# A hybrid encoder trunk on eight cores: the weight array's rows get 11,520 bytes of padding in device memory

### What is the reference?

```python
for layer in range(DEPTH):
    hn = rms_norm(h, norm_g[layer])
    i = layer // 2
    if layer % 2 == 0:
        z = hn @ w_in_ab[i]                      # 4096 x 8704
        q, k, v, gate_a, u_b, gate_b = jnp.split(z, AB_SPLITS, axis=-1)
        y_a = window_attention(q, k, v, rel_bias, attn_sinks[i]) * jax.nn.silu(gate_a)
        y_b = multiscale_pool(u_b, w_pool[i], pool_scale[i]) * jax.nn.silu(gate_b)
        h = h + jnp.concatenate([y_a, y_b], axis=-1) @ w_out_ab[i]      # 4096 x 4096
    else:
        z = hn @ w_in_c[i]                       # 4096 x 12288
        val, glu_gate, gate_c = jnp.split(z, 3, axis=-1)
        y_c = conformer_conv(val, glu_gate, dw_w[i], dw_b[i], ln_g[i], ln_b[i]) * jax.nn.silu(gate_c)
        h = h + y_c @ w_out_c[i]                 # 4096 x 4096
return rms_norm(h, final_norm_g)[:, N_META:]
```

### What does the change do?

The host array becomes two-dimensional: the 460 chunks of a partition stay side by side, and 2880 float32 of zeros (11,520 bytes) follow them, so that a partition's run starts 3,779,840 bytes behind the one before. Each transfer reads the same 128 rows of 32 KB (8 KB for the last four); the padding itself is never read. The place of partition p's run within 32,768 bytes was the same for every p, and is now 11,520 x p modulo 32,768 behind that of partition 0, which is different for each of the 128.

```diff
+PAD = 2880
...
                 sp.dma_start(raw[:, c % RING:c % RING + n, :].rearrange("p n w -> p (n w)"),
-                             wstream[:, c:c + n, :].rearrange("p n w -> p (n w)")).then_inc(raw_full[c % RING], 16)
+                             wstream[:, CH * c:CH * c + CH * n]).then_inc(raw_full[c % RING], 16)
...
-    wstream = np.stack([parts[name][NCH[name] * k + j] for name, k, j in streamed()], 1)
+    wstream = np.zeros((P, CHUNKS * CH + PAD), np.float32)
+    for c, (name, k, j) in enumerate(streamed()):
+        wstream[:, CH * c:CH * c + CH] = parts[name][NCH[name] * k + j]
```

### Where does the old version spend its time?

One profiled execution on the slowest core, in us unless ns is written; L12 is line 12 of the kernel. 1 busy time (PEld: TensorE's weight loads), 2 busy tenths in 40 slices (PEclk: granted clock), 3 DMA queues, 4 the chain that ended last, 5 costly groups with the idle time before them and its releaser, 6 DMA issues.

```text
span 1436.0 us, 9842 instructions; the slowest of 8 cores (1428.6 to 1436.0 us)
## 1 busy us (share of the span) xinstructions
PE 1016.1 (71%) x4600; PEld 367.8 (26%) x4600; DVE 191.1 (13%) x250; ACT 60.5 (4%) x113; POOL 0.5 (0%) x6
## 2 busy tenths in 40 slices
PE   4889999987767776766777776666757754544554
PEld 3445455332222222222222222222214310111111
DVE  6340000621000000001005004022050100000000
ACT  3000000221000000000000000000000000000000
POOL 0000000000000000000000000000000000000000
PEclk9778888799988889889888888987776677766766
DMA  9999999999999999999999999999999999999996
GB/s 297 337 339 343 343 341 344 341 343 339 348 345 343 347 346 348 342 345 344 345 347 346 343 345 345 347 341 344 350 337 340 350 345 342 345 348 346 342 348 229
DMA packets 19376, 488.25 MB, mean 340 GB/s; under 512 B 2436, under 2 KB 2564, under 8 KB 4232
## 3 DMA queue, kind: packets, MB, share of 16 engines
q1 hardware_dynamic: 18432, 486.29, 98.2%
q10 hardware_dynamic: 904, 1.34, 0.3%
HBM read 487.10 MB, written 0.52 MB: 340 GB/s over the span
## 4 chain that ended last, share of the span: by engine, by line
DMA 69%; PE 30%; SPq 1%; ACT 0%; issue 0%; DVE 0%; ACTq 0%
DMA raw<-w_stream 69%; PE ps L345 24%; PE ps L447 2%; PE ps L449 1%; PE ps L450 1%; PE ps L466 1%; SPq L299 0%; SPq L303 0%; PE ps L387 0%; PE ps L400 0%; ACT logits L856 0%; PE ps L413 0%; PE ps L429 0%; ACT L856 0%; PE ps L414 0%
## 5 line engine op out<-in xcount | busy, mean ns | idle before, releaser
L345 PE MATMUL ps<-raw,own 128*64 128x512 f32 (+1 forms) x2304 | 580.5, 744 | 225.7 <-DMA raw<-w_stream 223.3
L345 PEld LDWEIGHTS ps<-raw,own 128*64 128x64 f32 (+1 forms) x2304 | 169.0, 158 | 606.6 <-issue 401.3
L345 PE MATMUL ps<-raw,work 128*64 128x512 f32 x800 | 210.8, 685 | 73.1 <-DMA raw<-w_stream 73.1
L345 PE MATMUL ps<-raw,q 128*32 128x512 f32 x512 | 93.0, 891 | 93.5 <-DMA raw<-w_stream 93.5
L345 PEld LDWEIGHTS ps<-raw,work 128*64 128x64 f32 x800 | 65.6, 156 | 210.1 <-issue 152.2
L345 PEld LDWEIGHTS ps<-raw,q 128*32 128x32 f32 x512 | 20.8, 155 | 164.0 <-DMA raw<-w_stream 97.8
L742 DVE SCALAR_TENSOR_TENSOR work<-ps,root,work 128x512 f32<-128x512 f32 x4 | 3.0, 750 | 284.4 <-ACT work L898 284.4
L753 DVE TENSOR_TENSOR work<-work,cols 128x3968 f32<-128x3968 f32 x8 | 34.3, 4292 | 43.3 <-ACT work L804 43.1
L447 PE MATMUL ps<-work,raw 128*128 128x208 f32 x128 | 34.4, 400 | 4.0 <-DMA raw<-w_stream 4.0
L755 DVE TENSOR_REDUCE work<-work 128x128 f32<-128x3968 f32 x8 | 34.3, 4286 | 0.3
L447 PEld LDWEIGHTS ps<-work,raw 128*128 128x128 f32 x128 | 27.5, 226 | 15.3 <-issue 10.1
(11 more groups left out here) (115 smaller groups left out, 276.8 us busy)
## 6 DMA issues: line engine op xcount, KB each, us to landing
raw<-w_stream SPq DMA_DIRECT2D x114, 4096.0 KB, 27.9
raw<-w_stream SPq DMA_DIRECT2D x4, 1024.0 KB, 27.2
work<-x_t SPq DMA_DIRECT2D x8, 416.0 KB, 11.9
cols<-cols_in ACTq DMA_DIRECT2D x1, 568.0 KB, 19.5
out_t<-bias SPq DMA_DIRECT2D x2, 256.0 KB, 2.2
mats<-mats_in ACTq DMA_DIRECT2D x1, 256.0 KB, 11.9
cols<-cols_in ACTq DMA_DIRECT2D x1, 256.0 KB, 13.1
oh<-one_hot ACTq DMA_DIRECT2D x1, 198.5 KB, 6.2
```

The costliest lines, as they stand in the source:

```text
L345: mm = nc.tensor.matmul(ps[rows * s:rows * s + rows, bank, :], stationary(kb, s), w, start=kb == 0 and onto is None, stop=kb == k_blocks - 1)
```

### How fast was the old version?

| | before |
|---|---|
| time, median of 3 runs | 1438.68 us (1437.24 to 1439.08) |
| the profiled execution: its own time, and its span | 1437.78 us, 1436.0 us |
| spans of the 8 cores | 1428.6 to 1436.0 us |
| PE (TensorE matmul) busy | 1016.1 us, 71% |
| VectorE, ScalarE busy | 191.1 us, 60.5 us |
| moved by the DMA engines of the slowest core | 488.25 MB, mean 340 GB/s |
| read from device memory | 487.10 MB |
| weight transfers | 114 of 4096 KB, 4 of 1024 KB |

### What was expected?

The prediction took the weight stream to bound the kernel until 1427 us, with 9 us of small work after. From zero to a few microseconds gained it took off about 2 us, forecasting 1437 us, range 1420 to 1448.

### What happened to the run time?

About level: a run takes 0.19% more time than it did.

The changed kernel took 1439.29 us (median, 1438.1 to 1443.24) against 1436.95 us (1435.08 to 1439.08) of the kernel before, measured beside it: 12 runs of each, ratio 1.0019 with an interval of 1.0012 to 1.0027. That is 2.3 us slower, outside the noise of that comparison.

A forecast was written before the change was run, and what follows sets the result against it.

The forecast's parts named there:

- the weight stream sets the end: First microseconds to 1427 us: the weight stream bounds the kernel; 9 us of small work follow, untouched by the change.
- only the time of a packet could change: Weight stream: no packet, byte, issue or wait is added or removed, so only a 32 KB packet's time can move the end.
- more than two transfers are always in flight: Weight queue: a transfer takes 27.9 us, 4.19 MB at 345 GB/s is 12.2 us, so engines never wait for an issue.
- streams which start at like addresses drift apart by themselves: Weight stream: 32 KB streams starting together at like addresses drift apart, so most of any collision cost is already absent.
- the sum is zero to a few microseconds gained: 342 GB/s stretch: a rise to 346 would give back 4 us; about 2 us taken off, for 1437 us.
- odd multiples of 256 bytes might cost 1% of each packet: Rows in memory: extra pieces cost 14 us over 1390 us, for 1452 us; slower by over 0.2% had chance 0.24.
- like places collide all the time and evenly: Whole weight stream: parting places takes 1.5% off every packet, for 1417 us; faster by over 0.2% had chance 0.36.

### Why was the prediction wrong, point by point?

The main cause of the measured outcome, no gain: the rows of the kernel before, whose partitions lie 115 blocks of 32 KB apart, were already clear of the collision that padding can remove. Partitions at the same place within 32 KB ran at 338 GB/s and 1446 us when they were 129 blocks apart, and at 99 GB/s and 4960 us when they were 128 apart (4 MiB). Padding of 11,520 bytes took the 128-block layout to 336 GB/s and 1453 us, so the remedy works, but on a fault that this kernel did not have: its 115 blocks gave 340 GB/s, and no other placement tried was faster. That 115, like 129, is clear because it is odd is a guess from two numbers, as no even distance but 128 was run. A small rest of collisions hidden behind another limit of the stream isn't excluded either; removing it would gain nothing here.

- That the weight stream sets the end, and that only the time of a packet could change: right. Packets, bytes and the queue's fill are the same after (18432, 486.29 MB, 98.3%). The last chunk lands at 1427.7 us and 9.1 us of work follow, after 1427.2 and 8.8 us before. That more than two transfers are always in flight does not follow: a transfer takes 27.9 us from issue to landing at the median, and 4 MB at 345 GB/s take 12.2 us, which makes 2.3 in flight on the average and not at every moment. That the DMA engines don't wait for an issue is carried by their share of 1.00 in the long stretches. The Trainium skill, page "HBM Reference", section "Specifications (TRN2)", puts a core's share with both cores of a pair streaming at about 358 GB/s. The 345 GB/s of the long stretches are 96% of it; no run here streamed on one core of a pair alone, so whether the memory's share is the limit isn't shown.
- That streams which start at like addresses drift apart by themselves: wrong, though the forecast of little change came out. With a pitch of 4 MiB they stayed in each other's way for the whole 4960 us. Their rate stays low from one end to the other, at 77 to 128 GB/s in every slice of 124 us. The steady rate of the kernel before was no evidence of drift; it is that of rows which do not collide to begin with. The forecast of little change came out for another reason than the one given, which is luck.
- That the sum is zero to a few microseconds gained, of which 2 us were taken off, for 1437 us: this step failed. It let the 342 GB/s of the early stretch (36 to 400 us) rise to 346. That stretch showed 343 on core 7 and stayed at 342 on core 0, and later the rate of core 0 fell from 346 to 347 down to 344. The early stretch is the slower one in every layout that doesn't collide, whatever the addresses: 336 GB/s against 339 to 341 later with the array moved as a whole, 337 against 339 to 340 with 12,288 bytes of padding, 340 against 343 to 344 at 129 blocks (slowest core of each). In place of 2 us gained the comparison gave 2.3 us lost (1.0019, 1.0012 to 1.0027), still inside the stated range of 1420 to 1448 us. A difference of 4 GB/s between two stretches of one kernel was taken for a removable cost with no row to say that addresses made it. What makes the early stretch slower isn't shown.
- That odd multiples of 256 bytes might cost 1% of each packet, for 1452 us: wrong in size. Padding of 256 bytes, which has the same odd multiples, measured 1.0005 (0.9996 to 1.0015), and 12,288 bytes, which has none, 1.0006 (0.9997 to 1.0016).
- That like places collide all the time and evenly, for 1417 us: wrong for this pitch. Giving the partitions different places within 32 KB gained nothing, with 11,520 bytes (1.0019 and 1.0005), 256 bytes or 12,288 bytes, and partitions at one place within 32 KB ran at 338 GB/s when they were 129 blocks apart.

What stays open is the 0.19% itself. In the one pair of profiled executions it sits in the stream, where the mean last landing of the eight cores moved by 2.5 us. But the change measured a second time gave 1.0005 (0.9996 to 1.0014), and the difference between the two comparisons lies mostly in the kernel before, at 1436.95 and 1439.31 us, while the changed one took 1439.29 and 1439.78. Straddled 32 KB blocks and the larger allocation are out as its cause, the blocks if the array begins on a 32 KB boundary, since the whole array moved by 11,520 bytes in an allocation of the padded size took 1.0000 (0.9990 to 1.0009). The mean span of the eight cores scatters less than the slowest core's time. By it the ratios (intervals by resampling the runs) are 1.0005 (1.0001 to 1.0010) for the change measured the second time, 1.0005 (0.9999 to 1.0011) with 256 bytes, 1.0007 (1.0001 to 1.0012) with 12,288 bytes and 1.0000 (0.9996 to 1.0004) with the array moved as a whole. So a true cost near 0.05% of partitions lying at different places fits the runs; the rest of the 0.19% may depend on the chip or on where the arrays come to lie in memory. No run here parts these.

### What carries over to other kernels?

For a kernel bound by reads from device memory, work out the distance between the rows that its DMA engines read at the same time, and factor it. If it is a large power of two, try another distance: at 4 MiB, 11,520 bytes more or one block of 32 KB more was worth a factor of 3.4 here. If the queue already runs at 340 GB/s with all eight cores streaming, as it did at 115 blocks, expect nothing from padding. And do not read a DMA share of 1.00 as full speed: compare the GB/s beside it.

### What did the runs show of the hardware that was not expected?

- The distance between rows alone moved the stream from 340 to 99 GB/s, with the same packets and a DMA share of 1.00 in both.
- Parting the rows does not give the same rate in every way: 129 blocks of 32 KB cost 0.40% (0.25 to 0.54) and 4 MiB with 11,520 bytes 0.90% (0.77 to 1.04) more than 115 blocks, although none of them falls anywhere near the 99 GB/s. Why isn't shown.
- The same kernel took 1460.0 us beside one group of runs and 1439.3 us beside the other, on different chips: 1.4%, seven times the effect that was measured. Whether the chip makes the difference, or something else about the two groups, isn't shown.
- From 36 to 400 us the stream ran 1 to 6 GB/s slower than the rest, on every core, in every layout without the collision. Why isn't shown.
